# Four table conversions moved to the mixer, and three loads asked for at other times

**Trace summary.** The page is one execution under the profiler, slowest core; times in us unless marked ns, Lnnn a source line. Parts: engine busy times, 40 slices in busy tenths (PEclk is TensorE's granted clock), DMA queues, the critical chain, the costliest instruction groups (busy, mean ns, idle before and its releaser), DMA issues.

```text
span 3332.1 us, 45211 instructions; the slowest of 8 cores (3300.0 to 3332.1 us)
## 1 busy us (share of the span) xinstructions
PE 2587.3 (78%) x13117; PEld 1202.5 (36%) x13117; DVE 1988.0 (60%) x5481; ACT 1126.0 (34%) x1793; POOL 70.9 (2%) x118
## 2 busy tenths in 40 slices
PE   8364656572333659999988999997999999899996
PEld 1122222231122324444443444453444444344442
DVE  0223535454988426888855788884678886433223
ACT  0244342532234412244543234444224443311111
POOL 0100000001000000000000000000000000000000
PEclk9687778676655779999999999998999999999998
DMA  9888957649997795567775557677556677666662
GB/s 284 183 112 115 144 113 84 79 120 182 110 155 150 206 179 182 171 203 214 227 220 180 178 167 215 214 228 209 181 168 193 204 226 228 196 191 191 191 191 89
DMA packets 427986, 588.91 MB, mean 177 GB/s; under 512 B 17834, under 2 KB 283722, under 8 KB 419298
## 3 DMA queue, kind: packets, MB, share of 16 engines
q1 hardware_dynamic: 372980, 412.89, 41.7%
q0 software_dynamic: 45552, 106.01, 22.5%
q10 hardware_dynamic: 9216, 67.11, 5.8%
HBM read 580.21 MB, written 156.30 MB: 221 GB/s over the span
## 4 chain that ended last, share of the span: by engine, by line
PE 56%; DVE 16%; DMA 12%; issue 9%; ACT 5%; SPq 1%; DVEq 1%; POOL 0%; ACTq 0%; POOLq 0%
PE pp_psU L1230 21%; PE pp_psV L1244 20%; PE pp_psR L1177 3%; PE pp_psW L1211 3%; PE pp_psP L497 2%; DMA gate_scr<-sb_Wst 2%; PE pp_psG L597 2%; DVE sb_hotB L1525 2%; DVE sb_hotB L1528 2%; PE pp_psP L257 2%; DMA sb_xf<-x_scr 2%; DMA sb_wm<-w_mod 2%; DMA sb_U<-uv_scr 1%; DMA sb_wq<-wq_scr 1%; DMA sb_rg_g<-xp 1%
## 5 line engine op out<-in xcount | busy, mean ns | idle before, releaser
L1230 PE MATMUL pp_psU<-sb_h2T,sb_U 128*128 128x512 bf16 x4096 | 991.0, 386 | 25.2 <-DMA sb_U<-uv_scr 19.6
L1244 PE MATMUL pp_psV<-sb_V,sb_P 128*128 128x512 bf16 x4096 | 978.3, 382 | 29.0 <-DVE sb_acc L1552 15.1
L1340 ACT ACTIVATE sb_gl<-pp_psU 128x512 bf16<-128x512 f32 x512 | 304.6, 597 | 1089.1 <-PE pp_psU L1230 1088.7
L1244 PEld LDWEIGHTS pp_psV<-sb_V,sb_P 128*128 128x128 bf16 x4096 | 399.1, 98 | 502.9 <-issue 51.2
L1230 PEld LDWEIGHTS pp_psU<-sb_h2T,sb_U 128*128 128x128 bf16 x4096 | 399.1, 99 | 488.9 <-issue 56.9
L1552 DVE TENSOR_TENSOR sb_acc<-pp_psV,sb_acc 128x512 f32<-128x512 f32 x480 | 329.4, 686 | 382.9 <-PE pp_psV L1244 380.0
L1327 ACT ACTIVATE sb_Wst<-pp_psW 128x512 bf16<-128x512 f32 x512 | 277.4, 595 | 255.1 <-PE pp_psW L1211 205.1
L1211 PE MATMUL pp_psW<-sb_hotA,sb_hotB 128*128 128x128 bf16 x2048 | 184.5, 239 | 172.3 <-DVE sb_hotB L1528 124.7
L1538 DVE TENSOR_TENSOR sb_P<-sb_gl,sb_Wc 128x1024 bf16<-128x1024 bf16 x256 | 176.1, 688 | 221.5 <-ACT sb_gl L1340 207.3
L1211 PEld LDWEIGHTS pp_psW<-sb_hotA,sb_hotB 128*128 128x128 bf16 x2048 | 148.2, 106 | 248.3 <-issue 216.8
L1525 DVE TENSOR_TENSOR sb_hotB<-sb_iota,sb_ijgT 128x1024 bf16<-128x1024 bf16 x256 | 174.3, 681 | 20.9 <-ACT sb_ijgT L1317 10.5
(11 more groups left out here) (193 smaller groups left out, 2308.7 us busy)
## 6 DMA issues: line engine op xcount, KB each, us to landing
sb_U<-uv_scr SPq DMA_DIRECT2D x512, 256.0 KB, 4.5
sb_V<-uv_scr SPq DMA_DIRECT2D x128, 1024.0 KB, 5.8
gate_scr<-sb_Wst ACTq DMA_DIRECT2D x64, 1024.0 KB, 5.2
sb_Wc<-gate_scr SPq DMA_DIRECT2D x64, 1024.0 KB, 9.3
uv_scr<-peer_ut POOLq DMA_DIRECT2D x16, 2048.0 KB, 44.3
uv_scr<-peer_v POOLq DMA_DIRECT2D x16, 2048.0 KB, 61.8
sb_wm<-w_mod SPq DMA_DIRECT2D x24, 1024.0 KB, 14.9
sb_wq<-wq_scr SPq DMA_DIRECT2D x48, 256.0 KB, 5.5
```

The source lines that it names most:

```text
L1230: mm = pe.matmul(psU[n % 2][:], lhsT=U[n % 4][:, kc, :], rhs=h2T[g % 2][:, kc, :], start=(kc == 0), stop=(kc == KC - 1))
L1244: mm = pe.matmul(psV[n % 2][:], lhsT=P[ch % 2][:, b, k * 128:(k + 1) * 128], rhs=V[(2 * ch + cols) % 3][:, b, :], start=(b == 0), stop=(b ...
L1340: S.then_inc(act.activation(out=gl[n // 2 % 2][:, n % 2, :], in_=psU[n % 2][:], func=AF.Gelu_apprx_tanh), "gelu", n)
```

**Timings so far.**

| what (slowest core, profiled execution) | value |
|---|---|
| time of the profiled execution | 3333.26 us |
| span | 3332.1 us |
| TensorE busy | 2587.3 us (78%) |
| VectorE busy | 1988.0 us (60%) |
| ScalarE busy | 1126.0 us (34%) |
| VectorE busy from 800 to 1100 us (six windows of 50 us) | 273.5 us |
| TensorE busy from 1150 to 1250 us (two windows of 50 us) | 53.9 us |
| chain that ended last, by engine | TensorE 56%, VectorE 16%, DMA 12%, issue 9% |

**Task.**

```python
h = modulated_norm(x, g_mix, sh1, sc1)
q, k, v, xr, yg = mixer_inputs(h, w_in, conv_w, conv_b)
mix = concat([attend(q, k, v, sink), rglru_mixer(xr, yg, ...)])
x = x + ga1 * (mix @ w_out)
h2 = modulated_norm(x, g_ffn, sh2, sc2)
# peer(h2): per token and head
q1, q2 = split(h2 @ w_query)
v1, i1 = top_k(q1 @ sub_keys[0], 16); v2, i2 = top_k(q2 @ sub_keys[1], 16)
best, pos = top_k(v1[:, None] + v2[None, :], 16)      # expert ids from i1, i2
g = softmax(best)
act = gelu(h2 . u_tab[eid])
x = x + ga2 * sum(g * act * v_tab[eid])
y = rms_norm(x, g_final)
```

**Modification.** Sixteen conversions were issued in the mixer, eight in each half; now there are twenty, ten in each half, the five late ones at attention items 0, 2, 4, 6, 8 (before: 0, 3, 6). The first routing issues 8 conversions where it issued 12. The experts' shift, scale and norm gain rows are loaded in the latent half of the mixer, behind its last input tile, and no longer at the start of the experts; only the gate row stays there. In passes 0 to 2, TensorE's transposes of the normalised rows and ScalarE's copy of them come two half blocks later, the queries and the first selection two later, the later selections two, one and none; the loads of the first two query weights are issued at blocks 7 and 9 (before: 11 and 13), the others one block later than before.

```diff
@@ -33,15 +33,15 @@
 LAG = 1
 
 AT_NORM = lambda k: 2 + 6 * k
-AT_QUERY = lambda c: 28 + 4 * c
-
-AT_TOP = lambda k, step: (97, 114, 150, 186)[k] + (step if k == 0 else 2 * step)
-AT_HOT = lambda k, b: (115, 151, 187, 223)[k] + (b * 36 // 16 if k < 3 else b * 19 // 16)
+AT_QUERY = lambda c: 30 + 4 * c
+
+AT_TOP = lambda k, step: (99, 116, 151, 186)[k] + (step if k == 0 else 2 * step)
+AT_HOT = lambda k, b: (117, 152, 187, 223)[k] + (b * 35 // 16 if k < 3 else b * 19 // 16)
 
 AT_FINAL = lambda k: 7 + 4 * k
 
 
-ROUTE_CONV = 12
+ROUTE_CONV = 8
 PASS_CONV = 4
 AT_CONV = lambda i: 30 + 40 * i
 
@@ -370,7 +370,7 @@
         CONV_AT = []
         for s in range(2):
             CONV_AT += [("gy", (s, 1, 0)), ("qk", (s, ("q", 0, 1))), ("qk", (s, ("q", 0, 4))), ("qk", (s, ("q", 1, 3))), ("kv", (s, 3))]
-            CONV_AT += [("pv", (s, it)) for it in (0, 3, 6)]
+            CONV_AT += [("pv", (s, it)) for it in (0, 2, 4, 6, 8)]
 
         def convert(i):
             rows = slice(i // 2 * 1024, (i // 2 + 1) * 1024)
@@ -407,6 +407,8 @@
                 else:
                     for tl in range(NXT, 8):
                         load_x(1, tl)
+                    S.wait_ge(sp, "xn", (1, 7))
+                    sp_load_mods(0, "B", ga=False)
                     S.wait_ge(sp, "rnn_t")
                     S.then_inc(sp.dma_start(out=rn_d, in_=rnn_t[:]), "o_rn", by=16)
 
@@ -1031,7 +1033,7 @@
         def sp_experts():
             mixer_over(sp)
             S.then_inc(sp.dma_start(out=GFb[:], in_=gfin_d.to_broadcast([128, D])), "c_gfb", by=16)
-            sp_load_mods(0, "B")
+            sp_load_mods(0, "B", pro=False)
 
             def load_u(n):
                 if n >= 4:
@@ -1068,7 +1070,7 @@
             for i in range(4):
                 S.then_inc(sp.dma_start(out=wq0_buf(i), in_=wq16_d[i * 512:(i + 1) * 512, :].rearrange("(j p) x -> p j x", p=128)),
                            "wq0all", i, by=16)
-            wq_at = {AT_QUERY(c) // 2 - 3: c for c in range(16)}
+            wq_at = {AT_QUERY(c) // 2 - (3 if c >= 2 else 8): c for c in range(16)}
             for n in range(3):
                 load_u(n)
             load_w(0)
@@ -1155,7 +1157,7 @@
 
         def pe_route(g):
             for k in range(TPG):
-                yield AT_NORM(k) + 7
+                yield AT_NORM(k) + 9
                 t = g * TPG + k
                 S.wait_ge(pe, "c_identb")
                 S.wait_ge(pe, "h2b", (g, k))
@@ -1257,7 +1259,7 @@
                 if g * TPG + k > 0:
                     S.wait_ge(act, "sB_rs", (g, k - 1) if k > 0 else (g - 1, TPG - 1))
                 act_stats(x1_tile(g, k), stB, "sB", (g, k))
-                yield AT_NORM(k) + 8
+                yield AT_NORM(k) + 10
                 S.wait_ge(act, "h2tp", (g, k))
                 if g >= 2:
```

**Outcome.** New time over old: 1.0155, so slower.

The changed kernel takes 3385.76 and 3387.52 us where the kernel before takes 3333.12 and 3336.62: a ratio of 1.0155, with a 95% interval of 1.0112 to 1.0199, some 52 us.

What follows compares the result with a forecast made beforehand. The prediction took VectorE as the limit in the first routing, with waits for loads deciding at the turn-over and in the first pass. Its terms, 15 + 7 + 18 + 9 - 25 = 24 us less than 3333, gave 3309 us, range 3262 to 3346.

Steps and rivals of the forecast that it cites:

- query weights asked for earlier: In pass 0, asking for the first two query weights some four blocks earlier was to save 18 us of waiting.
- transposes moved later: Transposing normalised rows two half blocks later was to cut TensorE's wait by about 3 us in each of three passes: 9.
- the price of the conversions: Two conversions more, late in the mixer's context half, were to push the turn-over between the halves out by about 25 us.
- The first routing gives back 15 us without four conversions: In the first routing, taking away four of twelve conversions was to save 15 us, at most the 26.5 VectorE idles.
- The modulation rows loaded early save 7 us: At the start of the first routing, asking for these rows inside the mixer was to save 7 of a 15.85 us wait.
- The latent half has free DMA time for two more: In the mixer's latent half, the two added late conversions were to find free DMA time, with no cost in the sum.
- The strongest way to the other side: Turn-over delayed the full 45 us, nothing back from VectorE in the routing, U taking over the query-weight wait: about 3360 us.

**Why the prediction was wrong.**

Forecast were 3309 us, 24 less than before; the kernel takes 52 more. The steps that failed are the two on the passes: query weights asked for earlier and transposes moved later were to save 18 + 9 = 27 us there, and the passes took 30.8 us more. That is 58 of the 76 us by which the forecast missed; the price of the conversions was nearly right. The change does two harmful things of about the same size. The conversions moved into the context half hold the DMA engines while the latent half waits for its input: moved alone they cost 0.89% (0.60 to 1.19%), 32 us at that one place. The new half blocks of the passes cost 1.00% (0.58 to 1.43%) alone, 33 us of it in the passes. About 9 us come back from the early modulation rows and 4 in the first routing.

- *The first routing gives back 15 us without four conversions.* Mechanism right, size wrong: the four conversions moved alone gave 4.6 us of 317.6. VectorE is the limit, and was still busy 48.03 of 50 us with a DMA share of 0.21. Of the 26.5 us that VectorE idled from 800 to 1100 us it waited 12.9 for copies by ScalarE, and it waits as long for them with the change; its 10.4 us of waits for TensorE's products of the one-hot rows fell to 1.1 in the same part of the routing.
- *The modulation rows loaded early save 7 us.* Right: the step from the last residual sum to the first normalised row fell from 27.1 to 17.9 us, and stayed at about 28 in the four kernels without that load.
- *The first query weights asked for earlier save 18 us in pass 0.* Wrong. Asked for early in a kernel that was otherwise unchanged they saved nothing (ratio 0.9989): TensorE's wait for query weights fell by 8.9 us and its wait for U rose by 22.3. The first two loads landed in 4.92 and 7.66 us, ahead of the pass's own conversions, but the third, behind them, took 33.28, and U came late. GpSimd's queue, which carries the conversions, had 76.2% of the engines then; that the waits would go without the four conversions of pass 0 is argued, since no run leaves them out. The forecast saw that the wait could turn into one for U and still counted 18.
- *Transposes two half blocks later save 3 us in each pass.* This step failed. It took the normalising as fixed in time and let only TensorE move. On ScalarE the statistics of the next tile of residual rows, which VectorE needs to normalise it, come behind the copy of this tile's transposed rows in one sequence, so a later copy makes later statistics; VectorE waited for them with the eviction of TensorE's bank behind it. TensorE's wait for normalised rows fell from 86.4 to 44.4 us and its waits for evictions rose from 29.0 to 64.3. At the normalised rows of passes 1 and 2 (blocks 128 to 152 and 256 to 280) VectorE waited 23.6 us for statistics, before 5.8. With the statistics put ahead of the copy that wait is 2.6 us and these blocks take 240.9, against 258.9 with the change and 248.2 before: the late statistics were the loss there. Whether later transposes alone would gain is not shown, since the kernel before has the statistics behind the copy too. The Trainium skill says (PSUM — Partial Sum Buffer, "Engine vs sequencer instructions") that the queues of ScalarE and VectorE are strictly first in, first out; the order of these instructions in the trace agrees.
- *The later half blocks of the selection and the one-hot rows* had no term in the sum. Put alone into the kernel before, they cost 14.1 us in the passes, 11.3 of it in blocks 24 to 128 and the like stretches of the next two passes, about 5 us at one place of each, where the selection of one tile starts among the one-hot rows of the tile before. Why that order costs 5 us is open.
- *The extra conversions cost 25 us at the turn-over.* Nearly right in size, 31.7, but with the wrong transfer. The forecast named the load of the residual rows (32.57 us on the chain); that shared the engines with conversions already, and the last residual sum of the context half ends only 1.4 us later than before. What got longer is the load behind it, of latent tiles: on one core 42.2 us to landing in place of 12.0, while the conversions' queue took 50.5% of the engines in that window, before 5.1%. The Trainium skill says (DMA: Bandwidth & Descriptors, "Queues, rings and completion order") that each DMA engine goes round the queues that have work, packet by packet; the 1502 packets of the conversions' queue beside 1255 of the loads' in that window fit that, and no run tests it further.
- *The latent half has free DMA time for two more.* Right for two (its body 284.4 and 285.3 us). It is not free for four: with the two late ones of the context half put there as well, the latent input took 35.1 us again, but the step from the last residual sum to the routing 41.7 in place of 17.9 and the half's body 6 more, and the kernel was as slow as with the change (1.0145).

The strongest way to the other side, 45 us at the turn-over and nothing from routing and query weights, had the last two of its three parts nearly right; its 45 us were too much (31.7), and it lacked the passes. Left open is why blocks 0 to 24 take 7.7 us more: the query weights and the selection tables show 1.7 and 2.7 when changed alone, the conversions moved alone 4.0, all half blocks and query weights together 12.5, and the statistics put ahead of the copy give back 0.6. The cores of one execution differ by 7 there.

**What to carry to other kernels.**

A half block moved on one engine moves whatever stands behind it in that engine's sequence, so list that, and who waits for it, before a consumer is moved. Background transfers cost most here at a hand-over, where a stage waits for fresh data (32 us here), and little where a compute engine is the limit (4.6 us); look for the load behind the one that is on the chain. Asking for two loads earlier gained nothing here (ratio 0.9989), where the next load then took 33.28 us to land beside the same background transfers.

**What the runs showed of the hardware that was not expected.**

Issuing a transfer can itself stall. With the DMA engines full (share 0.98 from 1222 to 1265 us), SyncE was held 43.17 us at one issue of a query weight, and every U behind it came late; a later issue of the same kind of transfer takes 0.32 us, with a DMA share of 0.61 around it. SyncE's issues with the whole change, pass 0 (start us, us):

```profile
1221.99 43.17 SPq L1105 DMA_DIRECT2D sb_wq<-wq_scr  x1
...
1280.77 0.32 SPq L1105 DMA_DIRECT2D sb_wq<-wq_scr  x1
```

In the kernel before the same happened to one U, 33.68 us, and to one with the first query weights alone asked for earlier, 43.99 us. SyncE's later issues stand behind such a one, however early the program asks for them.
